# Long sequence's expert threshold search taken into the last attention tiles, the short one's unrolled

### What is the reference?

```
h = rmsnorm(x, norm_ffn)
aff = softmax(h @ w_router, axis=-1)        # tokens x 16
gates, idx = top_k(aff.T, cap)              # per expert; cap = 2 * tokens / 16
xe = h[idx]; hid = silu(xe @ w_gate) * (xe @ w_up)
out[idx] += (hid @ w_down) * gates
```

### Which lines change?

1. The long sequence's search leaves `routing` and goes into `attend_and_mix` (class `LongSearch`), on the raw-weight buffer `in_wo_raw`, which is free by then. Its softmax is formed on DVE and ACT around step (18, 1) to (19, 0), turned by PE in (19, 1). Then twelve turns follow, one behind `statistics` in each step from (19, 1) to (25, 0): 3 bits (7 tests of 256 columns) in kv 0, 2 bits (3 tests) in kv 1. For each turn PE sums over partitions with one more matmul (L1507 of the changed kernel) and ACT copies the sum out. Both matmuls of a tile stand in kv 1: behind the scores, and behind the mix. The two masks are stored to `long_masks` and loaded back in `routing`.
2. The short sequence's search stays in `routing`: 15 turns of 2 bits, written out without a loop, 3 tests of 128 columns, one linked instruction fewer per turn.
3. `norm_rows` uses `newton_row`: three linked TENSOR_SCALAR instead of four instructions. This holds for all 24 tiles.
4. Some semaphores are merged (`half_set` with `power`, `gain_in` with `stored` in `experts`), with the same waits in effect.

The core of the diff:

```diff
+def newton_row(dve, steps, rstd, var, tmp):
+    steps.link(dve.tensor_scalar(tmp, rstd, rstd, var, ALU.mult, ALU.mult))
+    steps.link(dve.tensor_scalar(tmp, tmp, -0.5, 1.5, ALU.mult, ALU.add))
+    steps.link(dve.tensor_scalar(rstd, rstd, tmp, None, ALU.mult))
...
+            def search_turn(i):
+                if i:
+                    tries = search.tries(i - 1)
+                    dve.wait_ge(turn_out, turns["count", i - 1] + 1)
+                    chain.link(dve.scalar_tensor_tensor(out=search.hits[:, 1:1 + tries], in0=search.total[:, :tries], scalar=float(CAPS[1]),
+                                                        in1=search.cand[:, :tries], op0=ALU.is_ge, op1=ALU.mult))
+                    chain.link(dve.tensor_reduce(search.cur, search.hits[:, :1 + tries], AX.X, ALU.max))
...
+                    for t in range(tries):
+                        if t >= 2:
+                            dve.wait_ge(tested, search.before[i] + t - 1)
+                        dve.tensor_scalar(search.tested[:, t % 2], search.turned, search.cand[:, t:t + 1], 0.0, ALU.is_ge, ALU.add,
+                                          accum_out=search.cnt[:, t:t + 1]).then_inc(tested, 1)
...
                     if ahead[0] < TT:
                         add_max(*ahead)
                         statistics(*ahead)
+                    if (b, kv) == SHARES_SHIFTED:
+                        shares_divided()
+                    searching(b, kv)
                     if kv == 0 and 0 <= b - 2 < TT:
                         variance(b - 2)
...
+                pe.matmul(turn_bank(n)[:, :search.tries(i)], search.same, search.cnt[:, :search.tries(i)], start=True, stop=True).then_inc(turn_mm, 1)
...
+            sp.dma_start(masksT[:, :, P:], long_masks).then_inc(const_in, 16)
...
-            dve.wait_ge(const_in, 32)
+            dve.wait_ge(const_in, 48)
...
-            with dve.Fori(0, TURNS) as i:
...
+            for i in range(TURNS):
```

More of the change, by code:

```diff
@@ L892, in load_bias, with __init__, part, tries @@
         sp.dma_start(self.bias[:, :], skew[:, :, :BAND]).then_inc(self.bias_in, 16)
+LONG_TILES = SEQS[1] // P
+SHARES_SHIFTED, SHARES_TURNED = (LONG_TILES + 3, 0), (LONG_TILES + 3, 1)
+TRIES, TURNS = 3, 15
+class LongSearch:
+    WIDE = 7
+    def __init__(self, room):
+        def part(start, n):
+            return room[:, start:start + n]
+        self.shares, self.turned, self.same = part(0, 2 * P).rearrange("p (t e) -> p t e", e=NE), part(256, 2 * P), part(512, P)
+        self.tested = part(640, 2 * 2 * P).rearrange("p (i n) -> p i n", i=2)
+        self.mx, self.sm = part(1152, LONG_TILES), part(1168, LONG_TILES)
+        self.steps, self.bits, self.cand, self.cnt, self.total = (part(1184 + 8 * i, self.WIDE) for i in range(5))
+        self.cur, self.hits = part(1224, 1), part(1224, self.WIDE + 1)
+        self.masks = part(1232, 4 * P).rearrange("p (m n) -> p m n", m=2)
+        first = LONG_TILES + 3
+        slots = [(first, 1)] + [(b, kv) for b in range(first + 1, first + 6) for kv in range(NKV)] + [(first + 6, 0)]
+        self.turn_at = {slot: i for i, slot in enumerate(slots)}
+        self.turns = len(slots)
+        self.bits_of = [2 if kv else 3 for _, kv in slots]
+        self.bits_of[-1] = 30 - sum(self.bits_of[:-1])
+        self.shift_of = [30 - sum(self.bits_of[:i + 1]) for i in range(self.turns)]
+        assert 0 < self.bits_of[-1] <= 3
+        self.finished = (first + 6, 1)
+        self.before = [0]
+        for i in range(self.turns):
+            self.before.append(self.before[-1] + self.tries(i))
+    def tries(self, i):
+        return 2 ** self.bits_of[i] - 1
+    def count_at(self, b, kv, place):
+        slot = (b, 1) if place == "route" else (b, 0)
+        if place == ("route" if kv == 1 else None) or (place == "scores" and kv == 1):
+            return self.turn_at.get(slot)
+        return None
 class TurnCount:
-    def __init__(self, tiles_of):
+    def __init__(self, tiles_of, search):
         self.number, n = {}, 0
@@ L905, in __init__ @@
                         n += 1
+                if search.count_at(b, kv, "route") is not None:
+                    self.number["count", search.count_at(b, kv, "route")] = n
+                    n += 1
                 if b >= 3:
@@ L1527, in _ @@
[L1527 to L1534 removed]
+                steps.link(dve.scalar_tensor_tensor(out=hit[:, :TRIES], in0=ps[:, 5, :TRIES], scalar=float(CAPS[0]), in1=cand[:, :].bitcast(F32),
+                                                    op0=ALU.is_ge, op1=ALU.mult))
@@ L1535, in _ @@
+                steps.link(dve.tensor_reduce(cur, hit[:, :], AX.X, ALU.max))
+            for mask, test in ((gtT, ALU.is_gt), (eqT, ALU.is_equal)):
+                dve.tensor_scalar(mask[:, :P], affT[:, :], cur, None, test).then_inc(masks_done, 1)
             dve.wait_ge(masks_t, 1)
@@ L2191, in build @@
                 first_in, first_tab, first_tab_in, inputs)
-        attend_and_mix(nc, inputs, mixT, f_keep, rows[:, 2:4], row, norm_ffn, w_router, x2, h2, logits)
+        attend_and_mix(nc, inputs, mixT, f_keep, rows[:, 2:4], row, norm_ffn, w_router, x2, h2, logits, consts["ranks"], long_masks)
     with ExitStack() as kept:
```

177 lines of the change are left out of this document (124 added, 53 removed).

### What does the profiler show before the change?

One profiled execution on the slowest core, in us unless ns is written; L12 is line 12 of the kernel. 1 busy time (PEld: TensorE's weight loads), 2 busy tenths in 40 slices (PEclk: granted clock), 3 DMA queues, 4 the chain that ended last, 5 costly groups with the idle time before them and its releaser, 6 DMA issues.

```text
span 2902.5 us, 42325 instructions
## 1 busy us (share of the span) xinstructions
PE 2734.8 (94%) x15505; PEld 2442.5 (84%) x15505; DVE 1471.9 (51%) x2881; ACT 1174.1 (40%) x2070; POOL 369.1 (13%) x300
## 2 busy tenths in 40 slices
PE   7999999699999981799999999999999999999996
PEld 6888878588888860799999999999999999999995
DVE  4334325567767647544444544544444454454358
ACT  4222215466666630343343434334334343433333
POOL 0000000222222200110111111011011111101100
PEclk9999999699999985899999999999999999999998
DMA  5222329555455431354544554455454455445545
GB/s 174 87 93 103 116 104 266 149 139 141 130 140 142 123 106 68 131 154 153 156 137 148 164 161 146 140 159 152 154 157 137 148 162 162 147 139 159 155 171 224
DMA packets 243908, 420.68 MB, mean 145 GB/s; under 512 B 12091, under 2 KB 93924, under 8 KB 243316
## 3 DMA queue, kind: packets, MB, share of 16 engines
q1 hardware_dynamic: 218788, 349.32, 36.8%
q0 software_dynamic: 25040, 70.33, 9.9%
HBM read 329.74 MB, written 91.96 MB: 145 GB/s over the span
## 4 chain that ended last, share of the span: by engine, by line
PE 57%; DVE 2%; issue 0%; DMA 0%; POOL 0%; ACT 0%; DVEq 0%; POOLq 0%; ACTq 0%
PE p_psum L117 19%; PE p_psum L119 18%; PE p_psum L118 18%; PE p_psum L2048 2%; PE p_psum L2035 1%; DVE we_raw L1978 1%; DVE we_raw L1964 0%; DMA p_xe<-h,p_idx_next 0%; DVE p_onehot L1875 0%; DVE p_xe L1964 0%; DVE p_xe L1978 0%; PE p_psum L2139 0%; PE p_psum L2138 0%; DVE p_hot L1942 0%; POOL p_xe L1754 0%
## 5 line engine op out<-in xcount | busy, mean ns | idle before, releaser
L1423 DVE TENSOR_TENSOR we_lo<-we_raw,we_hi 128x1024 fp32r<-128x1024 f32 x384 | 467.0, 1224 | 596.6 <-ACT we_hi L1418 596.1
L117 PE MATMUL p_psum<-p_xT_hi,we_hi 128*128 128x384 f32 x2048 | 693.0, 338 | 0.0
L119 PE MATMUL p_psum<-p_xT_hi,we_lo 128*128 128x384 f32 x2048 | 685.3, 335 | 0.0
L118 PE MATMUL p_psum<-p_xT_lo,we_hi 128*128 128x384 f32 x2048 | 685.0, 334 | 0.0
L1418 ACT ACTIVATE we_hi<-we_raw 128x1024 fp32r<-128x1024 f32 x384 | 400.9, 1057 | 5.9 <-DMA we_raw<-w_gate 5.7
L118 PEld LDWEIGHTS p_psum<-p_xT_lo,we_hi 128*128 128x128 f32 x2048 | 384.7, 188 | 0.6
L117 PEld LDWEIGHTS p_psum<-p_xT_hi,we_hi 128*128 128x128 f32 x2048 | 384.4, 188 | 0.6
L119 PEld LDWEIGHTS p_psum<-p_xT_hi,we_lo 128*128 128x128 f32 x2048 | 384.4, 188 | 0.0
L117 PE MATMUL p_psum<-we_hi,p_hid_hi 128*128 128x512 f32 x768 | 300.2, 391 | 0.0
L119 PE MATMUL p_psum<-we_hi,p_hid_lo 128*128 128x512 f32 x768 | 299.0, 389 | 0.0
L118 PE MATMUL p_psum<-we_lo,p_hid_hi 128*128 128x512 f32 x768 | 298.8, 389 | 0.0
(11 more groups left out here) (263 smaller groups left out, 4313.9 us busy)
## 6 DMA issues: line engine op xcount, KB each, us to landing
we_raw<-w_gate SPq DMA_DIRECT2D x32, 2048.0 KB, 7.8
we_raw<-w_up SPq DMA_DIRECT2D x32, 2048.0 KB, 8.4
we_raw<-w_down SPq DMA_DIRECT2D x32, 2048.0 KB, 8.1
rows<-x POOLq DMA_DIRECT2D x12, 1024.0 KB, 6.5
turned<-p_w_raw SPq DMA_DIRECT2D x24, 512.0 KB, 4.1
in_q_raw<-zT SPq DMA_DIRECT2D x48, 256.0 KB, 4.6
rows<-x SPq DMA_DIRECT2D x24, 512.0 KB, 5.8
h<-p_h SPq DMA_DIRECT2D x24, 512.0 KB, 2.6
```

The costliest lines, as they stand in the source:

```text
L117: pe.matmul(out, lhi, rhi, start=first, stop=False)
L118: pe.matmul(out, lhi, rlo, start=False, stop=False)
L119: return pe.matmul(out, llo, rhi, start=False, stop=last)
L1423: dve.tensor_tensor(self.lo[:, n % self.HL, ks], self.raw[:, n % self.RAW, ks], self.hi[:, n % self.HL, ks].bitcast(F32), ALU.subtract).th ...
```

### What were the times without the change?

| | us |
|---|---|
| median of 3 runs | 2905.09 |
| lowest, highest | 2902.29, 2906.19 |
| the profiled execution's own time | 2904.22 |
| its span | 2902.5 |
| PE busy | 2734.8 (94%) |
| DVE busy | 1471.9 (51%) |
| ACT busy | 1174.1 (40%) |
| POOL busy | 369.1 (13%) |

### What was predicted before the run?

PE, always busy, bounds the attention tiles; a DVE chain bounds routing. Attention +13.8 us and routing -25.9 us give -12.1 us: 2892.1 or 2893.0 by base, stated as 2892.5 us, with a range from 2884 to 2900.

### Did it help?

New time over old: 0.9955, so close to no change.

Six runs of the changed kernel have a median of 2893.01 us (2890.77 to 2896.51), six of the kernel before beside them 2905.66 us (2902.29 to 2907.37). The ratio is 0.9955, 95% interval 0.9944 to 0.9967: 12.65 us faster. The profiled execution took 2890.77 us with a span of 2889.1, granted clock 0.972. Its lines moved: L1218 is now L1310, L1229 L1321, L1213 L1305, L98 to L101 are L109 to L111, L1039, L1042, L1048 are L1109, L1112, L1118, and on PE L1272, L1317, L1337 are L1422, L1467, L1487.

The account below looks back on a forecast made before the run.

Parts of the forecast that it names:

- The turn in routing: Short search in routing: a turn falls from 3.51 to 1.79 us, so 15 turns save 25.8 us.
- The new load: Start of routing: DVE waits for one more load, the long masks; 1.0 us, bounds 0.5 and 1.5.
- The long turns: Attention tiles on DVE: 3-bit turn 3.64 us, 2-bit turn 2.04 us, the latter fitting kv 1's 3.84 us wait.
- The stretched tests of a rival: Tests take 0.48 us each or PE's gaps grow: +6, net -6, 2898.5 us; chance 0.15.
- The lock: kv 0: L1229 held until POOL's L1039 ends, making rows and `k_lo` late; PE loses 2.1 us at b = 20, 21.
- the first rival: L1229 not held by POOL: PE loses 1.05, 1.05, 0.9 us at b = 20 to 22; -15.1, 2889.5 us; chance 0.18.
- V: Start of `variance` on DVE in a kv-0 step, 997.59 in step (21, 0); V+x is x us later.
- The tiles: PE's losses at b = 19 to 25: 1.6, 5.1 (20 and 21 together), 2.3, 2.1, 0.4, 2.3; sum +13.8 us.
- PE's sums: Attention tiles on PE: 0.22 us for each sum over partitions, two in a tile.
- `newton_row` ahead of tile 19: Attention tiles before 19: gives nothing, since PE has no wait there.
- The rival on the far side: Slower: DVE bounds the last tiles, turns wait for their sums, kv 1 exposed too; +11, 2915 us; chance 0.05.

Follow-up runs that it names:

- The variance ahead of the turn: Changed kernel with the variance placed ahead of the search turn in every step, 3 bits still in kv 0: 2889.56 us, ratio 0.9950.

### Why was the prediction right, and where it was off?

The mechanism was as forecast: the turns in kv 0 push the variance, PE waits for the rows and then for `k_lo`, and routing gives back about twice what that costs. Routing came to -25.84 against -25.9, attention to +12.95 against +13.8. That the median of 2893.0 lies only 0.5 us above the forecast is in part luck, since the six runs spread by 5.7 us and some terms were off in opposite ways. By steps:

- **The turn in routing.** 1.82 us against 1.79. PE's sum took 0.44 us from the start of the last read to `hit`, and I had taken 0.38 from the earlier trace rows. That the idle 0.39 belonged to the loop was a reading of one row; the loop put back shows it. Fifteen turns of 1.83 us save 25.3 us and not 25.8. With the new load, what is left of -25.84 for the transposes, the copy and the masks is -1.3, where 1.1 was taken: the errors cancel.
- **The new load.** 0.78 us against 1.0. The 0.5 us for an issue that stood among its bounds rests on no row of this case.
- **The long turns.** 3.60 us against 3.64, and 2.0 against 2.04. The tests' own time of 0.48 us overlaps: they start 0.40 apart, as the ones of the earlier trace rows did, though they write f32. The stretched tests of a rival did not come.
- **The lock.** That L1229 would be held in kv 0 was the step on which the first rival hung, and it is held: 1.75 us. It was mis-sized. I let it start at V+1.77 and last until V+3.9, since I ran its whole 1.29 from the end of L1039. It started at V+1.94 (the three TENSOR_SCALAR take 0.74 us from first to next and not 0.58) and ended at V+3.69, 1.08 us behind POOL's end. The part of the instruction that lies ahead of the lock is not paid twice. So it lasted 1.75 us, about halfway between the 2.1 that was to show it held and the 1.3 that was to show it free; its start beside L1109 and its end behind it, and the stretched L1112, decide for held. `k_lo` ended at V+4.55 and not at V+4.75. It cost PE the 0.4 us that was forecast: the profile names only 0.19 of it as a wait, but L1422 starts 0.81 us behind the first turned row, where it was 0.42 before. The rows cost 1.48 us where 1.7 was taken.
- **The tiles.** b = 19: 1.61 against 1.6, but by luck: DVE's lateness cost 0.91 and not 1.1, the two transposes 0.48 and not 0.25. b = 20 and 21: 2.27 and 2.28 against 2.54. b = 22: 1.99 against 2.3. b = 23: 2.10 against 2.1. b = 24: 0.68 against 0.4; in step (24, 1) DVE waited 2.65 us for ACT's copy of the turn's sum, a round trip that I had not costed there. With one test in each turn the 0.68 was 0.43, so that part of it hangs on the tests; that the round trip is the rest is not shown. The last stretch: 2.02 against 2.3. The 0.85 us between 13.8 and 12.95 is nearly all in the three tiles with the lock (b = 20 to 22); b = 24 and the last stretch cancel.
- **PE's sums.** I took 0.22 us each; 0.19 to 0.20 fits the tiles in which DVE is no longer late.
- **`newton_row` ahead of tile 19** gives nothing, as put: alone it measures 0.9997. What I did not see is its worth inside the change. The prediction works with its 0.58 us and has no sum without it. Without it the median is 4.6 us higher, and PE's waits in the tiles 3.5 us. Of the change's three parts (long search out, short search unrolled, newton) the last is the smallest in code, and it carries some 3.5 to 4.6 of the 12.65 us of net gain.
- **The rival on the far side** (each turn waits for its sum's round trip, all of it exposed) fell: kv 1 kept 2.0 us of its wait with the turn of 2 bits and took one of 3 bits without loss.

The chance of 0.87 went to faster, and faster it was. The first rival's time, 2889.5, lies 3.5 us below the median and below the lowest of the six runs.

What this leaves of the change's own cost: 1.6 us for the shares in tile 19, 0.4 a tile for the sums, and the 3 bits in kv 0, which were in the wrong half. With the long turns in the half that has the wait, the same search cost 5.05 us in the tiles (136.08 minus 131.03) in place of 12.95.

### What carries over to other kernels?

Work that is slipped into a busy loop costs what it pushes, so look for each half step's own slack (here 3.84 us in one half and 0.7 in the other) and give the long piece to the half with the wait. A view of mean busy share says nothing on this. An instruction on one element can be the dearest in a chain when it reads two SBUF tensors beside GpSimd, and how much that matters shows only once the chain is on the critical path: test such an edit together with the change that puts it there.

### What did the runs show of the hardware?

- DVE's SCALAR_TENSOR_TENSOR with two SBUF tensors and GpSimd's TENSOR_TENSOR exclude each other in both directions: 1.75 in place of 1.28 us on DVE, then 1.86 in place of 1.01 on GpSimd. I had expected only the first to stretch, and GpSimd to start late.
- The three one-element TENSOR_SCALAR of `newton_row` are not held beside the same instruction: 0.27, 0.15 and 0.21 us in the changed kernel, and the same in "The variance ahead of the turn", where POOL stood idle beside them. The two-tensor form of the same arithmetic took 1.23 and 0.84. This does not hold for every TENSOR_SCALAR: the shift of seven integers took 0.41 in place of 0.17 us beside L1109.
- A held instruction has a first part that is not held up: L1321 ended 1.08 us behind L1109 and not 1.28, and 0.2 us of it beside L1112 cost nothing.
- A sum of 3 or 7 columns is two weight loads of 188 ns and two matmuls, and costs a busy PE some 0.2 us.
- PE's granted clock fell to 0.50 for 3.3 us in one tile of one run, behind a wait of 2.73 us, and not in another tile with the same wait; it cost 1.55 us.
- A hardware loop added 0.32 us to each passage on DVE, of which the overlap with PE's sum left 0.26, and 0.5 us at its exit.
